# Four layer norms of a two-layer denoising step: mean summed between the banks of the out projection, centring in quarters, modulation jobs behind the router, no meeting of all engines

### What does this kernel compute?

```python
def layer_norm(x, g, b):
    xc = x - x.mean(-1, keepdims=True)
    var = (xc * xc).mean(-1, keepdims=True)
    return xc * lax.rsqrt(var + EPS) * g + b

for layer in range(2):
    mp = ada_modulation(c_ctx, ada_w[layer], ada_b[layer])     # six vectors: shift, scale, gate, twice
    ms = ada_modulation(c, ada_w[layer], ada_b[layer])
    hp, hs = modulate(xp, mp[0], mp[1]), modulate(xs, ms[0], ms[1])
    op, os_ = mixer(hp, hs)            # layer 0: attention; layer 1: gated DeltaNet; each ends in an out projection
    xp = layer_norm(ALPHA * xp + mp[2] * op, ln_g[layer, 0], ln_b[layer, 0])      # site 0, site 2
    xs = layer_norm(ALPHA * xs + ms[2] * os_, ln_g[layer, 0], ln_b[layer, 0])
    hp, hs = modulate(xp, mp[3], mp[4]), modulate(xs, ms[3], ms[4])
    fp, fs = moe_ffn(hp, ...), moe_ffn(hs, ...)                # router, then 16 experts
    xp = layer_norm(ALPHA * xp + mp[5] * fp, ln_g[layer, 1], ln_b[layer, 1])      # site 1, site 3
    xs = layer_norm(ALPHA * xs + ms[5] * fs, ln_g[layer, 1], ln_b[layer, 1])
```

### What does the change do?

The mean of sites 0 and 2 is summed in pairs of chunks between the banks of the out projection (`mean_of`), and the last chunk of that projection gets a bank of its own, so that its residual add is split in two. Centring and squaring go in four quarters instead of two halves. ScalarE's share of the modulated output starts after the first normalised half instead of both, and the later modulation jobs move: their copies behind that share, their folds (`ada_columns`) and stores into the router. The meeting of all engines is taken out on every engine; TensorE instead waits for the modulated output (`ln_h`).

```diff
@@ -336,32 +336,46 @@
 
 
         LN_JOBS = {0: (13, 14, 15), 2: (22, 23)}
-        LN_JOB_BANKS = (4, 5, 0)
+        LN_JOB_BANKS = (4, 6, 7)
         LN_BANKS = ((6, 7), (0, 1), (6, 7), (0, 1))
 
+        RES_READY = [(0, 2, 4, 6, 7), (0, 2, 4, 6), (0, 2, 4, 6, 7), (0, 2, 4, 6)]
+
+        def res_parts(site):
+
+            return sum(len(p) for p in RES_READY[:site])
+
+        def mean_of(pe, site, c):
+            if c in RES_READY[site]:
+                pe.wait_ge(S("res_ready"), res_parts(site) + RES_READY[site].index(c) + 1)
+            last = pe.matmul(bank[LN_BANKS[site][0]][:, 0:T], c_("mean"), res[:, c, :], start=(c == 0), stop=(c == KC - 1))
+            if c == KC - 1:
+                last.then_inc(S("ln_mean"), 1)
+
         def ln_pe(pe, site):
-            for half, (name, src) in enumerate((("ln_mean", res), ("ln_var", act_t))):
-                for c in range(KC):
-                    if half == 0 and c % 2 == 0:
-                        pe.wait_ge(S("res_ready"), 4 * site + c // 2 + 1)
-                    if half == 1 and c % 4 == 0:
-                        pe.wait_ge(S("ln_sq"), 2 * site + c // 4 + 1)
-                    last = pe.matmul(bank[LN_BANKS[site][half]][:, 0:T], c_("mean"), src[:, c, :], start=(c == 0), stop=(c == KC - 1))
-                last.then_inc(S(name), 1)
-                if site in LN_JOBS:
-                    ada_rows(pe, LN_JOBS[site][half], bank[LN_JOB_BANKS[half]], LN_JOBS[site][0])
-            if site in LN_JOBS:
-                jobs = LN_JOBS[site]
+            jobs = LN_JOBS.get(site, ())
+            for c in range(0 if site % 2 else 6, KC):
+                mean_of(pe, site, c)
+            if jobs:
+                ada_rows(pe, jobs[0], bank[LN_JOB_BANKS[0]], jobs[0])
+            for c in range(KC):
+                if c % 2 == 0:
+                    pe.wait_ge(S("ln_sq"), 4 * site + c // 2 + 1)
+                last = pe.matmul(bank[LN_BANKS[site][1]][:, 0:T], c_("mean"), act_t[:, c, :], start=(c == 0), stop=(c == KC - 1))
+            last.then_inc(S("ln_var"), 1)
+            if jobs:
+                ada_rows(pe, jobs[1], bank[LN_JOB_BANKS[1]], jobs[0])
                 ada_columns(pe, jobs[0], bank[LN_JOB_BANKS[0]])
-                for k in range(2, len(jobs)):
-                    ada_rows(pe, jobs[k], bank[LN_JOB_BANKS[k]], jobs[0])
-                for k in range(1, len(jobs)):
-                    ada_columns(pe, jobs[k], bank[LN_JOB_BANKS[k]])
+            for k in range(2, len(jobs)):
+                pe.wait_ge(S("ln_eps"), site + 1)
+                ada_rows(pe, jobs[k], bank[LN_JOB_BANKS[k]], jobs[0])
+            if site < 3:
+                pe.wait_ge(S("ln_h"), 2 * site + 2)
 
         def ln_act(act, ch, site):
-            for h in range(2):
-                act.wait_ge(S("ln_centred"), 2 * site + h + 1)
-                act.activation(act_t[:, 4 * h:4 * h + 4, :], res[:, 4 * h:4 * h + 4, :], ACT.Square).then_inc(S("ln_sq"), 1)
+            for h in range(4):
+                act.wait_ge(S("ln_centred"), 4 * site + h + 1)
+                act.activation(act_t[:, 2 * h:2 * h + 2, :], res[:, 2 * h:2 * h + 2, :], ACT.Square).then_inc(S("ln_sq"), 1)
             jobs = LN_JOBS.get(site, ())
             if jobs:
                 ada_copy(act, jobs[0], bank[LN_JOB_BANKS[0]])
@@ -370,29 +384,30 @@
             act.wait_ge(S("ln_eps"), site + 1)
             ch.link(act.activation(rstd, rstd, ACT.Ln))
             act.activation(rstd, rstd, ACT.Exp, scale=-0.5).then_inc(S("ln_rstd"), 1)
-            for k in range(1, len(jobs)):
-                ada_copy(act, jobs[k], bank[LN_JOB_BANKS[k]])
             if site < 3:
 
-                act.wait_ge(S("ln_norm"), 2 * site + 2)
+                act.wait_ge(S("ln_norm"), 2 * site + 1)
                 for c in range(4, KC):
                     for s in range(2):
                         i = site * 16 + 2 * c + s
                         last = act.activation(act_t[:, c, s * P:(s + 1) * P], res[:, c, s * P:(s + 1) * P], ACT.Identity,
                                               scale=mod_g[:, i:i + 1], bias=mod_b[:, i:i + 1])
                 last.then_inc(S("ln_h"), 1)
+            for k in range(1, len(jobs)):
+                ada_copy(act, jobs[k], bank[LN_JOB_BANKS[k]])
 
         def ln_dve(dve, ch, site):
             dve.wait_ge(S("ln_mean"), site + 1)
             banks = [bank[b][:, 0:T] for b in LN_BANKS[site]]
             halves = [res[:, 4 * h:4 * h + 4, :] for h in range(2)]
-            for h in range(2):
-                dve.tensor_tensor(halves[h], halves[h], banks[0].unsqueeze(1).to_broadcast([P, 4, T]),
+            for h in range(4):
+                pair = res[:, 2 * h:2 * h + 2, :]
+                dve.tensor_tensor(pair, pair, banks[0].unsqueeze(1).to_broadcast([P, 2, T]),
                                   ALU.subtract).then_inc(S("ln_centred"), 1)
             dve.wait_ge(S("ln_var"), site + 1)
             dve.tensor_scalar(rstd, banks[1], EPS, None, ALU.add).then_inc(S("ln_eps"), 1)
             dve.wait_ge(S("ln_rstd"), site + 1)
-            dve.wait_ge(S("ln_centred"), 2 * site + 2)
+            dve.wait_ge(S("ln_centred"), 4 * site + 4)
 
             for h in (1, 0):
                 dve.tensor_tensor(halves[h], halves[h], rstd.unsqueeze(1).to_broadcast([P, 4, T]),
@@ -404,8 +419,8 @@
                 av = act_t[:, 0:4, :].rearrange("p c (s n) -> p (c s) n", s=2)
                 ch.link(dve.tensor_tensor(av, rv, bcast(mod_g[:, site * 16:site * 16 + 8], P), ALU.mult))
                 dve.tensor_tensor(av, av, bcast(mod_b[:, site * 16:site * 16 + 8], P), ALU.add).then_inc(S("ln_h"), 1)
-            for k, job in enumerate(LN_JOBS.get(site, ())):
-                ada_store(dve, job, bank[LN_JOB_BANKS[k]])
+            if site in LN_JOBS:
+                ada_store(dve, LN_JOBS[site][0], bank[LN_JOB_BANKS[0]])
 
         def ln_pool(pool, site):
 
@@ -413,7 +428,6 @@
             if site < 3:
                 pool.wait_ge(S("ln_h"), 2 * site + 2)
 
-            meet(pool, "pool")
             for c in range(KC):
                 i = site * 16 + 2 * c
                 pool.tensor_scalar(res[:, c, :], res[:, c, :], ln_scaled[:, 0 + i:i + 1],
@@ -462,6 +476,8 @@
 
             for n in range(4):
                 s, q = n // 2, n % 2
+                if n == 2:
+                    pe.wait_ge(S("ada_stored"), LN_JOBS[2 * L][0] + 1)
                 transposes(pe, bank[2 + n], [act_t[:, 4 * q + j, s * P:(s + 1) * P] for j in range(4)])\
                     .then_inc(S("htok_done"), 1)
                 if n == 0:
@@ -471,6 +487,8 @@
                                          start=True, stop=True)
                     last.then_inc(S("logits"), 1)
 
+            for k in range(1, len(LN_JOBS[2 * L])):
+                ada_columns(pe, LN_JOBS[2 * L][k], bank[LN_JOB_BANKS[k]])
             pe.wait_ge(S("chosen_ready"), L + 1)
             pe.matmul(bank[1][:, 0:32], c_("lt"), chosen, start=True, stop=True)
             pe.matmul(bank[1][:, 32:64], c_("mean"), chosen, start=True, stop=True).then_inc(S("rank_done"), 1)
@@ -712,6 +730,8 @@
                 dve.tensor_tensor(sel[:, s, 0:P].rearrange("p (e n) -> p e n", e=2),
                                   c_("iota")[:, 0:64].unsqueeze(1).to_broadcast([P, 2, 64]), bcast(fixed, 64),
                                   ALU.is_equal).then_inc(S("sel_ready"), 1)
+            for k in range(1, len(LN_JOBS[2 * L])):
+                ada_store(dve, LN_JOBS[2 * L][k], bank[LN_JOB_BANKS[k]])
             ch.link(dve.tensor_copy(cnt, two[:, 2]))
             ch.link(dve.tensor_tensor(cnt, cnt, two[:, 3], ALU.add))
             ch.link(dve.tensor_scalar(cnt, cnt, float(D), None, ALU.mult))
@@ -830,7 +850,7 @@
                         last = dve.scalar_tensor_tensor(r, bank[4 + b][:, o * T + s * P:o * T + (s + 1) * P],
                                                         gate_col(layer, 5, c, s), r, ALU.mult, ALU.add)
                 last.then_inc(S("res_ready"), 1)
-            dve.wait_ge(S("res_ready"), 8 * L + 8)
+            dve.wait_ge(S("res_ready"), res_parts(2 * L + 2))
 
 
         def moe_pool(pool, ch, layer):
@@ -854,6 +874,10 @@
 
             either(pool, L, ("xe_ready",), experts)
 
+        def out_bank(q, b, o):
+
+            return bank[5][:, 0:T] if (q, b, o) == (1, 1, 1) else bank[2 * q + b][:, o * T:(o + 1) * T]
+
         def out_pe(pe, layer, n0):
             for q in range(2):
                 k = wait_slot(pe, n0, q)
@@ -862,25 +886,32 @@
                     for o in range(2):
                         m = 2 * b + o
                         for c in range(KC):
-                            last = pe.matmul(bank[2 * q + b][:, o * T:(o + 1) * T], w[:, c, m * P:(m + 1) * P],
+                            last = pe.matmul(out_bank(q, b, o), w[:, c, m * P:(m + 1) * P],
                                              act_t[:, c, :], start=(c == 0), stop=(c == KC - 1))
-                    last.then_inc(S("mix_done"), 1)
```

(26 more changed lines are left out.)

### What did one profiled run look like?

The page is one execution under the profiler, slowest core; times in us unless marked ns, Lnnn a source line. Parts: engine busy times, 40 slices in busy tenths (PEclk is TensorE's granted clock), DMA queues, the critical chain, the costliest instruction groups (busy, mean ns, idle before and its releaser), DMA issues. The chain is left out here.

```text
span 1192.4 us, 13899 instructions
## 1 busy us (share of the span) xinstructions
PE 1007.3 (84%) x5516; PEld 581.6 (49%) x5516; DVE 343.1 (29%) x802; ACT 214.1 (18%) x503; POOL 139.3 (12%) x159
## 2 busy tenths in 40 slices
PE   4899997967999899969999867678696699898984
PEld 1344455843334333338777457568674243333333
DVE  0101126155001010133333176678427200101003
ACT  1211145031201010122333311111012021010102
POOL 1000000010000000000000165575001000000001
PEclk9899989988999999989999989989897899999998
DMA  9985761264699999993656300200052669999970
GB/s 383 426 340 215 306 237 54 82 271 172 258 413 428 428 427 427 429 404 142 255 215 235 136 7 1 71 1 1 1 207 76 268 244 429 427 428 426 429 311 36
DMA packets 22156, 299.48 MB, mean 251 GB/s; under 512 B 2561, under 2 KB 2689, under 8 KB 4033
## 3 DMA queue, kind: packets, MB, share of 16 engines
q1 hardware_dynamic: 20304, 291.38, 59.8%
q0 software_dynamic: 1776, 7.08, 1.6%
HBM read 295.31 MB, written 3.15 MB: 250 GB/s over the span
## 5 line engine op out<-in xcount | busy, mean ns | idle before, releaser
L514 PE MATMUL bank<-ring,arena 128*64 128x512 f32 (+1 forms) x1216 | 213.1, 594 | 7.2 <-DMA ring<-slots 5.8
L532 PE MATMUL bank<-ring,arena 128*64 128x512 f32 (+1 forms) x608 | 121.5, 670 | 23.4 <-DMA ring<-slots 17.7
L514 PEld LDWEIGHTS bank<-ring,arena 128*64 128x64 f32 (+1 forms) x1216 | 65.2, 125 | 149.7 <-issue 137.4
L786 DVE TENSOR_TENSOR arena<-arena,bank 128x256 f32<-128x256 f32 x30 | 12.6, 421 | 346.2 <-ACT arena L623 346.2
L926 PE MATMUL bank<-act_t,ring 128*128 128x256 f32 x384 | 91.5, 394 | 7.2 <-POOLq L277 7.2
L1437 PE MATMUL bank<-ring,act_t 128*128 128x512 f32 x192 | 87.2, 609 | 3.9 <-ACTq L277 3.9
L926 PEld LDWEIGHTS bank<-act_t,ring 128*128 128x128 f32 x384 | 74.1, 198 | 21.7 <-POOLq L277 7.6
L532 PEld LDWEIGHTS bank<-ring,arena 128*64 128x64 f32 (+1 forms) x608 | 34.8, 137 | 90.7 <-issue 79.0
L305 PE MATMUL bank<-ring,par 128*32 128x512 f32 x384 | 54.4, 690 | 15.3 <-DMA ring<-slots 14.2
L852 POOL COPY arena<-arena 128x512 f32 (+1 forms) x34 | 17.5, 513 | 422.0 <-PE bank L514 289.1
L540 PE MATMUL bank<-arena 64*128 64x256 f32 x480 | 59.9, 389 | 3.1 <-ACTq L443 1.7
(11 more groups left out here) (318 smaller groups left out, 1272.4 us busy)
## 6 DMA issues: line engine op xcount, KB each, us to landing
ring<-slots SPq DMA_DIRECT2D x138, 2048.0 KB, 12.1
cst<-consts SPq DMA_DIRECT2D x1, 1244.5 KB, 31.9
act_t<-x_t POOLq DMA_DIRECT2D x1, 1024.0 KB, 12.5
act_t<-state POOLq DMA_DIRECT2D x1, 1024.0 KB, 5.1
out_st<-arena POOLq DMA_DIRECT2D x4, 256.0 KB, 2.8
out_y<-arena POOLq DMA_DIRECT2D x2, 512.0 KB, 3.4
par<-params SPq DMA_DIRECT2D x1, 613.0 KB, 3.9
arena<-nat_bias POOLq DMA_DIRECT2D x1, 512.0 KB, 20.1
```

The lines of the kernel that those rows point to most:

```text
L514: last = pe.matmul(bk[to:to + wide, :], x[:, 4 * m + c, wide * e:wide * e + wide], w[:, c, 512 * t:512 * t + 512], start=(m == 0 and c == ...
L532: last = pe.matmul(bank[3][to:to + wide, :], ht[:, col + wide * e:col + wide * e + wide], w[:, f, 512 * t:512 * t + 512], start=(f == 0), ...
```

### How long did it take before?

| what | value |
|---|---|
| time, median of 3 runs | 1192.01 us (1190.55 to 1192.83) |
| the profiled execution: its time, its span | 1194.2 us, 1192.4 us |
| TensorE busy; mean granted clock | 1007.3 us (84%); 0.939 |
| VectorE, ScalarE, GpSimd busy | 343.1 us, 214.1 us, 139.3 us |
| out projection of layer 0 and the mean behind it, on TensorE | projection to 236.14 us, mean from 235.97 for 3.62 us, no idle row between them |
| the same in layer 1 | projection to 882.01 us, mean from 881.84 for 3.62 us |
| variance matmuls of one norm | 3.72 us |
| one store of a modulation job (VectorE, L324) | 0.17 to 0.23 us |
| longest wait of TensorE for the first expert product on VectorE (L786) | 10.4 us |
| site 3: variance from, GpSimd's scaling from | 1171.56 us, 1179.29 us |

### Faster or slower?

Faster: a run takes 0.89% less time than it did.

The changed kernel takes 1184.73 us (median of 13 runs) against 1195.32 us for the kernel before in the same comparison, a ratio of 0.9911 with a 95% interval of 0.9884 to 0.9939. On the 1192.01 us measured at first that is 10.6 us less, between 7.3 and 13.8. The two profiled executions have spans of 1192.4 and 1184.3 us, 8.1 us apart.

The account below looks back on a forecast made before the run. Each norm was taken as a serial chain across engines in which TensorE mostly waits. Gains of 3.3, 1.95, 1.9 and about 1.2 us at sites 0 to 3, less 0.6, gave 7.8 us: 1184.3 us, between 1180.5 and 1188.5.

Parts of the forecast that it names:

- The mean gains nothing: Interleaved mean in the out projection: nearly no gain, since TensorE already passes from projection into mean without idling.
- The variance starts earlier: Centring in quarters lets the variance start earlier: 0.62 us at site 0, likewise site 2, about 1.05 at site 1.
- The end is VectorE's half: Behind the variance, VectorE's last modulated half ends the norm: gains of 2.7, 0.9 and 1.3 us at sites 0 to 2.
- The whole stage moves with the norm: Experts behind the norms: first blocks free their slots, so an earlier norm end moves the whole stage; no separate size.
- The cost of the stores: Three stores now in VectorE's router chain, for whose end TensorE waits: a loss of about 0.6 us.
- A lower clock as the way to a slower kernel: TensorE, idling less, gets two hundredths off 0.939 over some 500 us: about 10 us lost, 1194.5 us; slower: chance 0.05.

### Why was the prediction right, and where a step was off?

**Main cause.** The change made the four norms shorter, by 8.23 us in the traces: 3.34, 1.81, 1.97 and 1.11 us at sites 0 to 3. Four things did it, each measured by undoing it alone in the changed kernel: centring and squaring in quarters (the norms grow by 3.31 us without it), the later modulation jobs out of the way of ScalarE (2.16 us), ScalarE's share of the next input starting after the first normalised half (2.11 us), and no meeting of the engines (1.52 us). They add up to 9.10 us, since the jobs and the wait for both halves hold up the same share at site 0. A norm here is one chain through TensorE, VectorE and ScalarE, and the next stage starts when it ends. The time fell from 1195.32 to 1184.73 us, ratio 0.9911 (0.9884 to 0.9939); the forecast was 7.8 us less than 1192.01, and the traced 8.1 us and the measured 10.6 (7.3 to 13.8) both agree with that. For the norms alone 8.35 us were forecast.

**The mean gains nothing: right.** The forecast said that TensorE already went from the projection into the mean without idling. From the first residual add of the out projection of layer 0 to the first centring the kernel takes 24.18 us before and after, and 24.18 with the mean put back behind the projection.

**The variance starts earlier: right.** The forecast was 0.62 us at sites 0 and 2 and 1.05 us at site 1; measured were 0.69, 0.68 and 0.96, and site 3 gained 0.95 in this way. At sites 0 and 2 job 13 or 22 no longer leaves a gap, and at sites 1 and 3 the first pair is centred and squared sooner. Finer pieces cost something: four centrings take 2.48 us where two took 2.35, four squares 2.42 where two took 2.19. It is small against the wait that they shorten.

**The end is VectorE's half: right.** Between the start of the variance and the next stage the forecast was a gain of 2.7, 0.9 and 1.3 us at sites 0 to 2; measured were 2.65, 0.85 and 1.29. Before, ScalarE's share had ended 2.16, 0.71 and 0.71 us behind VectorE's half, and the meeting came on top; TensorE now starts 0.06 us behind VectorE's last half. At site 3, for which 1.2 us were forecast, the norm gave 1.11: 0.95 by the earlier variance and 0.16 behind it. When the copies were put ahead of ScalarE's share again, ScalarE ended last and the norm of site 0 took 13.87 us in place of 11.72; when that share waited for both halves, 12.42.

**The whole stage moves with the norm: right.** The experts of layer 0 take 246.11 us from their first matmul to the next norm before and 246.04 after, those of layer 1 249.79 and 249.58, though the DMA engines are over nine tenths busy through most of them. The first slot load behind the router of layer 0 was issued at 281.68 us before and at 277.80 after, 3.88 us earlier, and the first expert matmul started earlier by as much (274.34 and 270.46).

**The cost of the stores: mis-sized.** The forecast took 0.6 us off for three stores that went into VectorE's router chain. At layer 0 the time from the rank matmuls to the product of the first expert block grew from 21.93 to 22.09 us, and it was 21.93 again with the jobs back in the norm: 0.16 us for two stores. At layer 1 the same stretch did not grow (26.61 us before, 25.56 after; 25.56 to 26.32 in five kernels with the store there, 26.11 to 26.61 in three without), and VectorE stood idle for 5.92 us ahead of that product. The third store had been given a price of its own in the sum without a row that shows what waits for it.

**A lower clock as the way to a slower kernel: it did not come.** In the two traces the mean granted clock fell from 0.939 to 0.927, but over thirteen runs of each its median is 0.935 in the changed kernel and 0.933 in the kernel before, so the change did not lower it. Most of the fall in the traces lies ahead of the first norm: up to the out projection of layer 0 the clock was 0.95 before and 0.89 after, from there on 0.94 and 0.93. The other way round, a higher clock cannot stand in for the shorter norms. Filling TensorE's gaps in the kernel before, with all else as it was, raised the clock behind sites 0 and 1 (0.68 to 0.85, 0.80 to 1.00) and took 1.7 us off the trace from the out projection of layer 0 on; the time was 0.9982 (0.9957 to 1.0007) of the kernel before.

**Left out of the forecast: the stretches between the norms.** The router of layer 0 ran 0.55 us faster to the rank matmuls. That belongs to the moved jobs: with the jobs back inside the norm it took 10.54 us, and 9.86 to 9.98 in the five kernels with them moved. The clock in that stretch rose with it, 0.68 before, 0.84 after and 0.69 with the jobs back, and filling TensorE's gaps in the kernel before brought 9.92 us at 0.85. So the clock is the likely way, though no run changed it alone. The router of layer 1 gained 0.75 us and the DeltaNet 0.67, and the out projection of layer 1 and the stretch behind site 3 lost 1.28 and 0.80 us. In the eight kernels the router of layer 1 takes 9.91 to 11.10 us and the DeltaNet 317.19 to 319.71, in an order that does not go with the change, so one profile each does not settle these.

**What stays open.** The traces hold 8.1 us, the medians 10.6. Both lie within the interval, and the start of the out projection of layer 0, which nothing in the change touches, lay anywhere from 202.60 to 212.21 us in the profiles of eight kernels. That the traced 8.1 us come so near to the forecast 7.8 is in part luck, since the unforecast stretches nearly cancel. Beyond the 8.23 us of the norms, only the 0.55 us of the router of layer 0 was shown to come from the change, less the 0.16 us of its stores.

### What carries over to other kernels?

Where a norm or a softmax is a serial chain across engines, look at what releases the next stage and put nothing else on that engine ahead of it; work that is due later goes behind. Cut the first step of such a chain into smaller pieces where the consumer waits for a whole one (quarters in place of halves gave 0.7 to 1.0 us a norm; finer ones were not tried), and leave alone a part whose engine has no gap, as the mean here. When the effect is below one per cent, compare the lengths of stretches that the change touches: norms that an edit left alone agreed within 0.02 us from kernel to kernel, while whole spans moved by several us for reasons elsewhere. Look at the granted clock even then: the one exception was a norm whose variance ran at 0.68 of the clock and took 1.69 us longer.

### What did the runs show of the hardware?

The profiles differ most ahead of the first norm, by TensorE's granted clock and far from the change. The windows of 150 to 180 us, the attention of layer 0, which all these kernels share; first the changed kernel with the mean behind the projection, then that with the jobs inside the norm:

```profile
150.00:180.00 30.00, 28.61 (x218) 19.99 (x220) 11.99 (x43) 15.30 (x55) 0.00 (x0) 1.00 0.73 279
```

```profile
150.00:180.00 30.00, 28.61 (x140) 18.98 (x144) 7.80 (x28) 10.16 (x38) 0.00 (x0) 0.62 0.55 208
```

At a mean granted clock of 1.00 TensorE ran 218 matmuls in that window, at 0.62 only 140, and the out projection began at 202.60 and 212.21 us. Full speed is 2.4 GHz and the lower level half of it, so a mean of 0.62 means most of the window at 1.2 GHz. The six other kernels lie between these ends in clock and start, or close to them (0.83 and 205.85 us in the kernel before, 0.77 and 206.18 us in the changed one, 0.60 and 210.78 us with the meeting put back). The Trainium skill (TensorE: Matmul & The Clock Gate, "What's actually happening") says that how many matmuls of one kernel run at the lower rate differs between runs. The traces agree as far as they go, with one profile of each kernel: the first 7 us of an out projection hold 19 to 26 matmul records, at clocks of 0.57 to 0.78.

The mean clock of an execution says little on its own: it was 0.939 in the trace before and 0.927 in the one after, and the kernel became faster. Part of the fall lies where it cost little: from 30 to 60 us the clock was 0.89 before and 0.73 after, with the DMA engines busy throughout in both, and the out projection of layer 0 still began at 205.85 and 206.18 us.
